# A two-layer mixer and expert kernel: the v gathers enter GpSimd's queue two steps earlier, ahead of each step's u gather

**Profiler page.** How to read it: one execution, slowest core, us unless ns; L and a number is a source line. 1 busy time by engine, 2 the same in 40 slices (tenths; PEclk the granted TensorE clock), 3 DMA queues, 4 the chain that set the end, 5 groups by cost and what they waited for, 6 DMA issues and landing times. The chain is left out here.

```text
span 5804.5 us, 61213 instructions
## 1 busy us (share of the span) xinstructions
PE 4031.9 (69%) x23448; PEld 2385.4 (41%) x23448; DVE 3210.0 (55%) x7529; ACT 860.4 (15%) x1595; POOL 2768.2 (48%) x2602
## 2 busy tenths in 40 slices
PE   7889787777998976554466567888898844444444
PEld 5677543445565844321234224456686500000000
DVE  5421576657854755575654444745375556566442
ACT  2311121224010111110010101233210100000000
POOL 0000044555552456677777771000015677777776
PEclk9999898789999998766587678899999955555555
DMA  7545377787997999999999994121469999999999
GB/s 278 200 171 167 125 260 262 259 302 270 331 365 267 330 362 389 389 360 386 396 406 407 403 393 157 39 55 52 128 224 367 355 410 405 395 405 391 408 404 373
DMA packets 628564, 1747.35 MB, mean 301 GB/s; under 512 B 84344, under 2 KB 182520, under 8 KB 626608
## 3 DMA queue, kind: packets, MB, share of 16 engines
q0 software_dynamic: 379904, 1384.47, 62.3%
q1 hardware_dynamic: 216880, 302.74, 15.6%
q10 hardware_dynamic: 31488, 56.23, 2.7%
HBM read 1711.16 MB, written 32.07 MB: 300 GB/s over the span
## 5 line engine op out<-in xcount | busy, mean ns | idle before, releaser
L3387 POOL DMA_INDIRECT arena<-in_peer_u,arena x1280 | 1400.1, 1094 | 2034.1 <-DVE arena L2337 1120.3
L2379 DVE CUSTOM_DVE_ANT_0 arena<-arena 128x1024 f32<-128x1024 f32 x1280 | 1547.8, 1223 | 1122.5 <-DMA arena<-in_peer_u,arena 1094.7
L1450 PE MATMUL bank<-arena 128*32 128x256 f32 x10240 | 1108.2, 525 | 1327.8 <-DMA arena<-in_peer_v,arena 1311.5
L3387 POOL DMA_INDIRECT arena<-in_peer_v,arena x1280 | 1343.6, 1050 | 597.9 <-issue 322.0
L1450 PEld LDWEIGHTS bank<-arena 128*32 128x32 f32 x10240 | 245.5, 126 | 2117.6 <-DMA arena<-in_peer_v,arena 1866.0
L1326 PE MATMUL bank<-arena 128*128 128x256 f32 x2560 | 639.9, 410 | 16.6 <-DVE arena L2296 11.3
L873 PE MATMUL bank<-arena 128*128 128x512 f32 (+1 forms) x1600 | 629.7, 545 | 22.7 <-issue 11.6
L1326 PEld LDWEIGHTS bank<-arena 128*128 128x128 f32 x2560 | 521.4, 207 | 139.8 <-issue 58.6
L873 PEld LDWEIGHTS bank<-arena 128*128 128x128 f32 x1600 | 311.4, 202 | 284.2 <-issue 267.8
L1404 PE MATMUL bank<-arena 128*128 128x256 f32 x1280 | 303.4, 395 | 13.2 <-issue 12.0
L1348 PE MATMUL bank<-arena 128*128 128x256 f32 x1280 | 289.3, 381 | 1.8 <-issue 1.6
(11 more groups left out here) (281 smaller groups left out, 3849.4 us busy)
## 6 DMA issues: line engine op xcount, KB each, us to landing
arena<-in_w_in SPq DMA_DIRECT2D x152, 1024.0 KB, 9.0
arena<-in_mod_w POOLq DMA_DIRECT2D x20, 2048.0 KB, 11.6
arena<-in_peer_wq SPq DMA_DIRECT2D x40, 1024.0 KB, 5.7
arena<-in_w_branch SPq DMA_DIRECT2D x30, 1024.0 KB, 5.2
arena<-in_w_out SPq DMA_DIRECT2D x20, 1024.0 KB, 11.6
arena<-in_peer_u,arena POOLq DMA_INDIRECT x1280
arena<-in_peer_v,arena POOLq DMA_INDIRECT x1280
arena<-in_w_branch SPq DMA_DIRECT2D x20, 512.0 KB, 9.5
```

What stands on the lines that cost most here:

```text
L1450: i = mm(banks[6 + b // 2][32 * j:32 * j + 32, (b % 2) * W:(b % 2 + 1) * W], G["ws"][:, b % 2, SUB * m:SUB * (m + 1)], G["row"][ROW_BUFFER ...
L2379: v.tensor_tensor_reduce(u, u, G["beside"][n // SUB % 2], 1.0, 0.0, ALU.mult, ALU.add, G["dots"][n // SUB % 2][:, n % SUB:n % SUB + 1]).th ...
L3387: fl.done(eng.indirect_dma_start(G["row"][x], None, table, bass.IndirectOffsetOnAxis(ids[:, n:n + 1], 0)), f"row_landed{x}", (kind + "_lan ...
```

**Old kernel.**

| what | value |
|---|---|
| time, median of 3 runs | 5824.99 us (5803.77 to 5836.15) |
| the profiled execution's own time | 5806.26 us |
| its span | 5804.5 us |
| TensorE matmuls busy | 4031.9 us (69%) |
| VectorE busy | 3210.0 us (55%) |
| GpSimd busy | 2768.2 us (48%) |
| ScalarE busy | 860.4 us (15%) |
| DMA, all queues | 1747.35 MB, mean 301 GB/s |
| of it the gathers' queue | 1384.47 MB, 62.3% of the 16 engines' span |

**Task.**

```python
def peer_ffn(h, wq, keys, u, v):
    tokens = h.reshape(-1, PEER_TOKENS, d)                # blocks of 128 tokens
    def block(xb):
        # q = xb @ wq, scores against 2 x 128 keys, top 16 of each, top 16 of the 256 sums
        ...
        expert = i1 * PEER_KEYS + i2                      # 8 heads x 16 = 128 experts per token
        gate = jax.nn.softmax(cv, axis=-1)
        u_sel = jnp.take(u, expert, axis=0)               # rows of 1024 float32
        v_sel = jnp.take(v, expert, axis=0)
        act = jax.nn.gelu(jnp.einsum('nd,nhkd->nhk', xb, u_sel).astype(jnp.float32), approximate=False)
        return jnp.einsum('nhk,nhkd->nd', (gate * act).astype(dt), v_sel)
    return lax.map(block, tokens).reshape(bsz, t, d)

for l in range(DEPTH):
    o_lat, o_ctx = token_mixer(...)                       # conv, retention, mLSTM, attention, gated merge
    x = x + ga1 * o_lat
    x = x + ga2 * peer_ffn(modulate(x, norm2_g[l], sh2, sc2), ...)
    if not last:
        ctx = ctx + cga1 * o_ctx
        ctx = ctx + cga2 * peer_ffn(modulate(ctx, ...), ...)
return rmsnorm(x, final_g)
```

**Change tried.** In GpSimd's program the v gather of a step is now of row k-34, not k-36, and is issued before the step's u gather. The table that gives each gather its buffer, and the reader that it waits for, follows the same order; sizes of the rings stay, and so do the programs of the other engines. With four v buffers, v of row k-34 waits for the product of row k-38.

```diff
 LAG = 36
+V_AHEAD = 2
@@ gather_tables
-            for kind, row, ring, step in (("u", k, (0, 1, 2, 3) if few else (8, 9, 10, 11, 0, 1, 2, 3), "dot"),
-                                          ("v", k - LAG, (4, 5, 6, 7) if few else (12, 13, 4, 5, 6, 7), "v_summed")):
+            for kind, row, ring, step in (("v", k + V_AHEAD - LAG, (4, 5, 6, 7) if few else (12, 13, 4, 5, 6, 7), "v_summed"),
+                                          ("u", k, (0, 1, 2, 3) if few else (8, 9, 10, 11, 0, 1, 2, 3), "dot")):
@@ gathers (GpSimd)
+                    if LAG - V_AHEAD <= k < peer_rows(call) + LAG - V_AHEAD:
+                        it, n = place(call, k + V_AHEAD - LAG)
+                        if n == 0:
+                            eng.wait_ge(*at("idxt", it))
+                        gather("v", it, n)
                     if k < peer_rows(call):
                         it, n = place(call, k)
                         if n == 0:
                             eng.wait_ge(*at("idxu", it))
                         gather("u", it, n)
-                    if k >= LAG:
-                        it, n = place(call, k - LAG)
-                        if n == 0:
-                            eng.wait_ge(*at("idxt", it))
-                        gather("v", it, n)
```

**Effect.** Change in run time: +0.71%.

The changed kernel takes 5853.54 us (median of 9 runs, 5841.31 to 5862.13) against 5813.47 us for the kernel before (9 runs beside them): the ratio is 1.0071, 95% interval 1.0056 to 1.0086. It is slower, by about 40 us, and outside the range that was forecast (5735 to 5850 us, with 5797 us as the forecast). The profiled execution has a span of 5845.8 us against 5804.5 us.

The account below looks back on a forecast made before the run. DMA was taken to bound the gather-only stretches, TensorE to be near its limit beside mixers. About 80 us won, less 25, left 55, about half lost to full DMA: 5825 - 28 = 5797 us, range 5735 to 5850.

Parts of the forecast that it names:

- TensorE waits for v because v stands behind u gathers that wait for VectorE; half of its 165.2 us go.: Where mixers run beside gathers: about 80 us of TensorE's 165.2 us wait for v guessed to be removable waits behind VectorE.
- VectorE waits 25 us more for u.: Stages with four v buffers: a u gather's lead can be two steps, not four; 25 us added to VectorE's 199.0 us.
- The same sum: Where mixers run beside gathers: about 80 us won, 25 us given back, 55 us remaining before the loss to DMA.
- Where the kernel is nothing but gathers, from 2400 to 3500 us and from 4600 us on, the change is worth zero.: In these 2304 us DMA is 100% and 101% busy; no byte or gather is removed, so priced at zero.
- Half of what is won is lost again, since DMA is nearly full.: From 1500 us on: about half of the remaining 55 us is lost, leaving a net gain of some 28 us.
- The strongest way to the other side: Where TensorE is later: u gathers wait for step k-2, 158.0 us grow by half, 5900 us; slower by over 0.5%: 0.18.

**Why the prediction was wrong.**

The main cause: GpSimd issues both kinds of gather from one queue in order, and the change put each u gather behind a v gather whose buffer TensorE frees only two steps earlier in its fixed program, where the u gather's own buffer is free four steps earlier (stages with four buffers each). VectorE then waits for u 433.4 us instead of 199.0 us between 700 and 2400 us, and TensorE's mixer work waits for VectorE. With the very same queue, but TensorE's products with v moved two steps earlier in its own program, VectorE waits 271.9 us, and the kernel takes 0.9936 times the time of before instead of 1.0071 times. (The same move of the products with u first and the v gathers moved along gave only 0.9976.)

Step k is the step whose u row is k. The table goes by the last TensorE step that the u gather of row k stands behind, in the stages with four u and four v buffers (waits from 700 to 2400 us; the ring of u itself asks for VectorE's step k-4). The variant with three u buffers is not in it:

| kernel | TensorE step | VectorE waits for u, us | TensorE waits for v, us | ratio |
|---|---|---|---|---|
| v two steps later in the queue | k-7 | 98.4 | 326.5 | 1.0587 |
| before | k-5 | 199.0 | 165.2 | 1 |
| before, gathers and products of v two steps earlier | k-5 | 195.4 | 167.1 | 0.9976 |
| v first in each step, not earlier | k-4 | 263.0 | 130.4 | 0.9968 |
| the queue of the change, products two steps earlier | k-4 | 271.9 | 123.3 | 0.9936 |
| v first, one step earlier | k-3 | 343.3 | 99.2 | 0.9967 |
| v first, products two steps later | k-2 | 420.5 | 93.0 | 1.0015 |
| the change: v first, two steps earlier | k-2 | 433.4 | 81.7 | 1.0071 |

Both waits follow the step, to within 13 us, whether it was moved in GpSimd's queue or in TensorE's program. The time has a flat best at k-4 and k-3.

Where u has eight and v six buffers, the stretch between the transposes at 2665 and 3038 us, with the second layer's context mixer beside, goes the same way in the main. Each row is one trace, and differences of 2 us mean nothing: three more kernels with the order of before in this stage took 373.5, 374.2 and 375.6 us.

| kernel | TensorE step | stretch, us |
|---|---|---|
| v two steps later in the queue | k-9 | 366.4 |
| before | k-7 | 373.7 |
| before, gathers and products of v two steps earlier | k-7 | 372.9 |
| the queue of the change, products two steps earlier | k-6 | 375.5 |
| v first in each step, not earlier | k-6 | 378.0 |
| the change here only, with six u and eight v buffers | k-6 | 378.1 |
| v first, one step earlier | k-5 | 383.9 |
| v first, products two steps later | k-4 | 382.6 |
| the change here only | k-4 | 387.7 |
| the change | k-4 | 388.1 |

Point by point:

- "TensorE waits for v because v stands behind u gathers that wait for VectorE; half of its 165.2 us go." Right in kind, and 83.5 us of them went (165.2 to 81.7 us); the size had been a guess, so that it fits so well is luck.
- "VectorE waits 25 us more for u." This is the step that failed. It was 234.4 us more (433.4 less 199.0), nine times as much. The prediction had named the mechanism, a lead of two steps instead of four, but sized it by a guess. There were warnings: GpSimd already stood 158.0 us behind TensorE while TensorE's products were five steps back for each u, and TensorE's program holds mixer products of about 10 us between two steps (9.57 us at 1250 us in the kernel before).
- The same sum took a microsecond of VectorE's wait for a microsecond of time. From 705 to 2273 us TensorE's waits for DMA fell by 72.8 us, which is the gain that was forecast, but its waits for VectorE rose by 62.8 us, for ScalarE by 13.6 us, and its idle time with no visible releaser by 17.1 us. The forecast had 25 us in place of these 93.5 us.
- "Where the kernel is nothing but gathers, from 2400 to 3500 us and from 4600 us on, the change is worth zero." Right for the second stretch, wrong for the first. A mixer still runs in part of it, and the block from 2665 to 3038 us took 14.4 us longer. With the change made only in the stages with eight u and six v buffers, the kernel took 1.0035 times the time of before. A busy DMA was taken as a sign that the order of the gathers could do no harm there. But DMA moved 389 GB/s in this block instead of 400 GB/s, while GpSimd stood 41.0 us behind TensorE instead of 25.3 us, up to 16.6 us at once instead of 8.8 us.
- "Half of what is won is lost again, since DMA is nearly full." Not tested; no net gain came to be halved.
- "The strongest way to the other side: each u gather waits for TensorE's step k-2, VectorE stalls, TensorE's mixer products wait for VectorE, and the 158.0 us grow by half, for 5900 us." This is the mechanism that was seen, with 463.5 us instead of some 237 us, and at a lower price: 5853.54 us. Being slower in whatever way had been given a chance of 0.18.

Why 234 us more of waiting on VectorE cost only 40 us: the time went up only by what reached TensorE. Between the first pair of marks (781.8 us before, 799.2 us after) TensorE was busy as long as before, and its idle time grew by 17.6 us: 28.3 us less for DMA against 26.7 us more for VectorE, 13.6 us more for ScalarE, which itself waited 16.8 us longer for VectorE at that line, and 5.6 us more with no visible releaser.

What stays open: the time is not a function of the two waits alone. With products two steps later the waits are nearly those of the change, yet the kernel takes 1.0015 and not 1.0071, and part of its loss lies where the change lost nothing. Having the gathers and products of v two steps earlier (`LAG`, the steps between the dot of a row and its product with v, 34 instead of 36) gave 0.24% with u first and 0.32% with v first (0.9936 against 0.9968), and seemingly nothing with one step ahead where buffers are few (0.9983 against 0.9967). `LAG` also moves where the steps lie between the mixers' instructions, and where VectorE and ScalarE close a block of 128 tokens, and that was not taken apart. That the loss reaches TensorE by way of VectorE is read from the waits and the marks; no run changed that way alone.

**What to carry to other kernels.**

When one in-order queue feeds two consumers, work out for each entry the latest step, in every consumer's own program, that anything ahead of it waits for. Pulling one stream forward takes its lead out of the other stream's, and the best place here was where the queue waits for both consumers at about the same step (k-4 and k-4). A lead can be moved from either end: the same queue was 0.7% slower or 0.6% faster than before, by where the consumer's work stood in its own program. And price a wait by the engine it ends on: add up what the engine near its limit waits for, by releaser, before and after.

**What the runs showed of the hardware that was not expected.**

The queue is far less forgiving in one direction. Counted against the u gather of the same step, the change moves v three steps forward and cost 0.7%. Moving v two steps back cost 5.9%: TensorE, which was 71% to 92% busy there before, then waits 326.5 us for v between 700 and 2400 us, up to 24.8 us at once.

And a stretch in which DMA is busy throughout can still get longer when only the order of the gathers changes: the one from 2665 to 3038 us, at a DMA share of 1.02 and 400 GB/s, grew by 14.4 us, at 0.99 and 389 GB/s after.
